# Second-pass pool sums on GpSimd, and a reordered softmax, in a hybrid pooling, gating and cross-attention block

**Profiler page.** How to read it: one execution, slowest core, us unless ns; L and a number is a source line. 1 busy time by engine, 2 the same in 40 slices (tenths; PEclk the granted TensorE clock), 3 DMA queues, 4 the chain that set the end, 5 groups by cost and what they waited for, 6 DMA issues and landing times.

```text
span 2632.5 us, 38408 instructions; the slowest of 8 cores (2609.5 to 2632.5 us)
## 1 busy us (share of the span) xinstructions
PE 2576.2 (98%) x12654; PEld 1223.8 (46%) x12654; DVE 1630.6 (62%) x2557; ACT 587.0 (22%) x1143; POOL 342.9 (13%) x419
## 2 busy tenths in 40 slices
PE   9999999899999999999998999999999999999997
PEld 4565545544444444444443444444444444444443
DVE  4644333367686677677552578438677668667655
ACT  4300334331101101111363104442110110110113
POOL 2000000150000000000051004233000000000016
PEclk9999999999999999999999999999999999999999
DMA  9889986845355445546789437215445435444543
GB/s 239 135 146 157 210 191 155 201 81 96 69 97 92 87 75 101 91 73 121 176 191 244 82 65 166 91 65 97 87 75 98 94 69 97 92 87 74 100 92 128
DMA packets 67964, 308.38 MB, mean 117 GB/s; under 512 B 7488, under 2 KB 9664, under 8 KB 46272
## 3 DMA queue, kind: packets, MB, share of 16 engines
q0 software_dynamic: 41424, 243.84, 49.7%
q1 hardware_dynamic: 26352, 62.09, 7.5%
HBM read 494.68 MB, written 26.74 MB: 198 GB/s over the span
## 4 chain that ended last, share of the span: by engine, by line
PE 91%; DMA 5%; DVE 2%; issue 1%; POOL 0%; ACT 0%; DVEq 0%; ACTq 0%; POOLq 0%; SPq 0%
PE ps L1122 55%; PE ps L866 15%; PE ps L1049 4%; PE ps L1173 4%; PE ps L1073 4%; PE ps L997 3%; PE ps L899 2%; DMA xT<-x 2%; DMA wsl<-w_o 1%; PE ps L817 1%; PE ps L833 1%; DMA wsl<-w_u 1%; DMA xst<-x 1%; PE ps L845 1%; DVE hT L1827 1%
## 5 line engine op out<-in xcount | busy, mean ns | idle before, releaser
L1122 PE MATMUL ps<-hT,wsl 128*128 128x512 bf16 x1344 | 317.5, 379 | 0.0
L1122 PE MATMUL ps<-hT,wx 128*128 128x512 bf16 x1344 | 303.8, 379 | 0.0
L1122 PE MATMUL ps<-hx,wsl 128*128 128x512 bf16 x1344 | 303.8, 379 | 0.0
L866 PE MATMUL ps<-hT,wsl 128*128 128x512 bf16 x1280 | 284.8, 383 | 2.0 <-DVE hT L1827 1.9
L1122 PEld LDWEIGHTS ps<-hx,wsl 128*128 128x128 bf16 x1344 | 131.5, 98 | 158.6
L1122 PEld LDWEIGHTS ps<-hT,wsl 128*128 128x128 bf16 x1344 | 131.5, 98 | 158.6
L1122 PEld LDWEIGHTS ps<-hT,wx 128*128 128x128 bf16 x1344 | 131.5, 98 | 158.6
L1122 PE MATMUL ps<-ym,wx 128*128 128x512 bf16 x864 | 203.3, 379 | 0.0
L866 PEld LDWEIGHTS ps<-hT,wsl 128*128 128x128 bf16 x1280 | 125.5, 99 | 155.7 <-issue 12.0
L668 POOL TENSOR_TENSOR hx<-hx 128x512 f32<-128x512 f32 x119 | 151.3, 1272 | 80.3 <-ACT hx L1217 67.9
L1122 PE MATMUL ps<-hx,wx 128*128 128x512 bf16 x672 | 158.7, 379 | 0.0
(11 more groups left out here) (218 smaller groups left out, 3336.2 us busy)
## 6 DMA issues: line engine op xcount, KB each, us to landing
wsl<-w_gate POOLq DMA_DIRECT2D x44, 1024.0 KB, 8.2
wsl<-w_up POOLq DMA_DIRECT2D x44, 1024.0 KB, 8.2
wsl<-w_down POOLq DMA_DIRECT2D x48, 768.0 KB, 6.4
xst<-x SPq DMA_DIRECT2D x96, 256.0 KB, 5.2
wsl<-w_out POOLq DMA_DIRECT2D x16, 1024.0 KB, 10.8
y<-xT SPq DMA_DIRECT2D x32, 512.0 KB, 9.0
xT<-x POOLq DMA_DIRECT2D x16, 512.0 KB, 30.1
wsl<-w_a POOLq DMA_DIRECT2D x8, 1024.0 KB, 11.9
```

The lines of the kernel that those rows point to most:

```text
L866: m = pe.matmul(ps[:, b, :], lhsT=w[:, k, cc * 128:(cc + 1) * 128], rhs=src[:, k, :], start=(k == 0), stop=(k == KC - 1))
L1122: mm = pe.matmul(ps[:, banks.bank["made", p, *what, r], :], lhsT=w[:, k, :], rhs=moving(what, m, k), start=(opens and k == 0), stop=(k == ...
```

**Starting point.**

- time, median of 3: 2633.49 us (2632.6 to 2634.55)
- the profiled execution's own time: 2634.22 us
- its span, slowest core (core 6): 2632.5 us; the cores 2609.5 to 2632.5 us
- TensorE busy: 98% of the span
- VectorE, ScalarE, GpSimd busy: 62%, 22%, 13%
- TensorE waits for the scaled probabilities, whole span: 5.5 us, 3 times, longest 2.7 us
- granted clock, 1692 to 1696 us: 0.50

**Computes.**

```python
h = rmsnorm(x); proj = h @ w_in                      # 2048 -> 3072
# mixer A: four groups of 256 channels, trailing windows w = 2, 4, 8, 16
p_g = trailing_mean(a_g, w_g) - a_g ; y_pool = (p_g @ pool_w[g]) * pool_scale
# mixer B: u * (W_s v + b), W_s 128x128 blocks of positions
x = x + concat(y_pool, y_sgu) @ w_out
h = rmsnorm(x)                                       # cross-attention, 4 heads, 256 memory tokens
s = (h @ w_q) . k * 512**-0.5 ; p = softmax(s)       # each token and head over 256 keys
x = x + (p . v) @ w_o
x = x + (silu(rmsnorm(x) @ w_gate) * (rmsnorm(x) @ w_up)) @ w_down
return rmsnorm(x)
```

**Patch.** In the second pass GpSimd makes the halo extension, the carry copy and the sums of each group, with scratch tiles of their own for each half; VectorE does the last step (scale and subtract) at the start of a later section. In the softmax, VectorE does the previous block's copy and reciprocal before this block's maximum, ScalarE scales the previous block before it makes this block's exponentials, and TensorE makes both second-pass token statistics after the second score block. ScalarE's first snapshot of a combined output panel moves forward, and two FFN normalisations follow each late output instead of one.

```diff
+            def pool_tile(g, t):                       # GpSimd
+                w = 2 ** (g + 1)
+                A = aext[t]
...
+                cy = carry[:, 2 * g:2 * g + 2, :]
+                if t == 0:
+                    gp.wait_ge(*pool_step.at("carry", 0, g, 1))
+                if g > 0:
+                    gp.wait_ge(*pool_step.at("pbf", 1, g - 1, t))
+                gp.wait_ge(*dve_out.at("a", 1, t, 2 * g))
+                gp.wait_ge(*dve_out.at("a", 1, t, 2 * g + 1))
+                step(gp.tensor_copy(out=A[:, :, 0:HALO], in_=cy), "ext", g, t)
+                if t == 0:
+                    step(gp.tensor_copy(out=cy, in_=A[:, :, T:LX]), "carry", g, t)
+                src, m, n = A, 1, 0
+                while m < w:
+                    dst = ptmp_of[t][n % 2]
+                    step(gp.tensor_tensor(out=dst[:, :, 2 * m - 1:LX], in0=src[:, :, 2 * m - 1:LX],
+                                          in1=src[:, :, m - 1:LX - m], op=ALU.add), "sum", g, t, n)
+                    src, m, n = dst, 2 * m, n + 1
...
                     add_squares_until(p, max(0, outputs_before(p, before) - 2))
+                    if p == 1 and before[0] == "wa":
+                        pool_tile(before[1], 0)
                     gp.wait_ge(*summed.at("panel", BEFORE[j]))
                     gp.wait_ge(*w_land[s].at(BEFORE[j]))
...                                                     # (the weight load is issued here)
+                if j >= NSLOT and PANELS[BEFORE[j]][0] == "wa" and SLOT_OF[PANELS[BEFORE[j]]][1] == BEFORE[j]:
+                    pool_tile(PANELS[BEFORE[j]][1], 1)
...                                                     # TensorE, score blocks
-                    late = 1 if beside("xattn", p) else 0
-                    if n - late in (0, 1):
-                        stat_tok("xattn", p, n - late)
+                    if beside("xattn", p):
+                        if n == 1:
+                            stat_tok("xattn", p, 0)
+                            stat_tok("xattn", p, 1)
+                    elif n in (0, 1):
+                        stat_tok("xattn", p, n)
...                                                     # ScalarE, output panels
+                        if t == 0 and split_panel(p, i + 1):
+                            snapshot(i + 1)
...                                                     # ScalarE, score blocks
                 for n, (hf, blk) in enumerate(SCORES):
+                    if n >= 1:
+                        p_norm(n - 1)
                     if n < 2:
                         rtok_of("xattn", p, n)
...
                     m.then_inc(*act_out.tick("s", p, hf, blk))
-                    if n >= 1:
-                        p_norm(n - 1)
...                                                     # VectorE, input projection
+                def pool_end(g, t):
+                    w = 2 ** (g + 1)
+                    dve.wait_ge(*gp_step.at("sum", g, t, g))
+                    if g > 0:
+                        dve.wait_ge(*summed.at("pm", p, t, 2 * g - 1))
+                    dve.scalar_tensor_tensor(out=pbf[t][:, :, :], in0=ptmp_of[t][g % 2][:, :, HALO:LX], scalar=1.0 / w,
+                                             in1=aext[t][:, :, HALO:LX], op0=ALU.mult, op1=ALU.subtract
+                                             ).then_inc(*pool_step.tick("pbf", p, g, t))
+                POOL_END = {("a", 1): 0, ("a", 2): 1, ("a", 3): 2, ("u", 3): 3}
                 for name, g in IN_ORDER:
+                    if p == 1 and (name, g) in POOL_END:
+                        for t in range(2):
+                            pool_end(POOL_END[name, g], t)
...
-                            pool_group(g, t)
+                            if p == 0:
+                                pool_group(g, t)
...                                                     # VectorE, score blocks
                 for n, (hf, blk) in enumerate(SCORES):
+                    if n >= 3:
+                        p_turned(n - 3)
+                    if n >= 1:
+                        p_rec(n - 1)
                     dve.wait_ge(*summed.at("s", p, hf, blk))
...                                                     # (maximum, and its scaling)
-                    if n >= 1:
-                        p_rec(n - 1)
-                    if n >= 3:
-                        p_turned(n - 3)
...                                                     # VectorE, late outputs of cross-attention
-                        for _ in range(min(len(early), 1 if len(tail) > 12 or tail.index((t, oc)) < 6 else 2)):
+                        for _ in range(min(len(early), 2)):
                             normalise(0, early.pop(0))
```

More of the change, by code:

```diff
@@ L361, in _program @@
                for i in range(2)]
+        ptmp_of = [ptmp, [room[1][:, 8 * LX + 2 * T + i * 2 * LX:8 * LX + 2 * T + (i + 1) * 2 * LX]
+                          .rearrange("p (a n) -> p a n", a=2) for i in range(2)]]
         vT = room[1][:, 12 * T:16 * T].bitcast(BF16).rearrange("p (c m) -> p c m", c=KC)
@@ L433, in _program @@
         pool_step = signal("pool_step")
+        gp_step = signal("gp_step")
         soft_act = signal("soft_act")
@@ L445, in _program, with pooled @@
         banks = Banks(known.get("banks"))
+        def pooled(p, g, t):
+            return pool_step.at("pbf", p, g, t)
         def evicted(key):
@@ L697, in add_squares_until, with step @@
                     added[p] += 1
+            def pool_tile(g, t):
+                w = 2 ** (g + 1)
+                A = aext[t]
+                def step(ins, *key):
+                    ins.then_inc(*gp_step.tick(*key))
+                    gp.wait_ge(*gp_step.at(*key))
+                if (g, t) == (0, 0):
+                    for tt in range(2):
+                        for i in range(8):
+                            gp.wait_ge(*y_stored[tt][i].at(0))
+                cy = carry[:, 2 * g:2 * g + 2, :]
[14 more added lines that the diff above has]
+                    src, m, n = dst, 2 * m, n + 1
             load_x(0, 0, 2)
@@ L852, in pool_mm @@
                 for t in range(2):
-                    pe.wait_ge(*pool_step.at("pbf", p, g, t))
+                    pe.wait_ge(*pooled(p, g, t))
                     for oc in range(2):
@@ L1344, in out_to_h, with snapshot @@
                     square(xR[:, t, oc, :], T, "xattn", p, t, oc)
+                def snapshot(i):
+                    act.wait_ge(*summed.at("product", p, "wout", i, 2))
+                    if i - 2 in SPLIT_PANELS:
+                        act.wait_ge(*out_y_added.at(p, i - 2))
+                    act.activation(out=out_y[i], in_=psum("made", p, "wout", i, 0), func=AF.Copy
+                                   ).then_inc(*act_out.tick("second", p, "wout", i))
                 for i in range(8):
                     if split_panel(p, i):
[L1348 to L1352, removed]
+                        if i > SPLIT_PANELS[0]:
+                            snapshot(i)
                         if split_panel(p, i - 1):
@@ L1652, in dve_prog @@
                             else:
-                                dve.wait_ge(*pool_step.at("pbf", p, g - 1, t))
+                                dve.wait_ge(*pooled(p, g - 1, t))
                             for cc in range(2):
```

**After the run.** Change in run time: -0.41%.

The changed kernel takes 2622.85 us (median of 5; 2619.48 us the lowest), the kernel before, timed beside it, 2632.88 us. The ratio is 0.9959 with a 95% interval of 0.9947 to 0.9971: 10 us faster, at least 7.6 us by the interval. One of the five executions took 3051 us, with four cores at a granted clock near 0.84; the ratios here, and the medians of the experiments, leave such executions out. The profiled execution took 2625.21 us; its slowest core is now core 2, where it was core 6.

The account below looks back on a forecast made before the run. TensorE, busy 98% of the span, was taken to bound the kernel. Terms 2.9 + 5.3 + 1.3 + 1.5 + 0.5 = 11.5 us, with 1 us kept back, gave 2623 us, range 2618 to 2630.

Parts of the forecast that it names:

- the score blocks: Second pass softmax: normalisation first removes TensorE's 2.69 us wait and 2.6 us of slow clock; 5.3 us saved.
- the wait at the last of them: Last score block of the second pass: TensorE's wait of 1.34 us goes too, counted as 1.3 us.
- the waits of the input projection: Second pass input projection: moving VectorE's last pool step one section later removes about 2.9 us of TensorE waits.
- a sum of 1,054 elements on GpSimd: Group 3 pool sums: estimated 2.6 us each, about 11 us for four on one half, arriving in time.
- the wait for the probabilities in the first pass: First pass softmax: the like wait of TensorE goes too, 1.5 us saved.
- the earlier FFN normalisation: FFN normalisation made earlier: perhaps 0.5 us saved.
- the snapshot of a combined output panel: ScalarE's snapshot moved forward: claimed to give nothing.
- evictions behind the last pool step: Last u section: VectorE's final pool step now delays evictions; 1 us kept back.
- its way to a loss: GpSimd's sums hold back the load behind group 3 about 5 us; late panel, halved clock, about 2636 us; slower: 0.04.

**Why the prediction was right in its total, and where its terms were off.**

The main cause of the measured 10 us is the order of work in the score blocks, ScalarE's above all. Before, the scaling of the first block's probabilities stood behind the second block's token statistics and exponentials. TensorE waited 2.7 us for it and ran at the lower clock (granted 0.50) for a while. The reciprocal that the scaling needs (L1796), the exponentials (L1383) and the scaling (L1372), kernel before, core 6:

```profile
1687.32 0.17 DVE L1796 RECIPROCAL prec<-psumd 128x2 f32<-128x2 f32 x1 [0.47 <-ACT sgt L1383]
...
1690.23 0.55 ACT L1383 ACTIVATE sgt<-ps,nmr,rtok_x 128x256 f32<-128x256 f32 x1
...
1690.77 0.90 ACT L1372 ACTIVATE hx<-sgt,prec 128x256 bf16<-128x256 f32 x2
```

VectorE had the reciprocal ready at 1687.49 us, 3.3 us before the scaling began, so at this wait ScalarE's order was what held it. The new orders of ScalarE and VectorE were only tried together. With them alone, on the kernel before, the score stretch falls from 65.33 to 60.10 us and the attention outputs from 58.10 to 56.59 us: 6.7 of the 8.7 us that the second pass gained.

The prediction put 5.3 us on the score blocks and 1.3 us on the wait at the last of them. The mechanism was right, and 5.13 + 1.52 us were measured, but the first agreement is partly luck. The time at the lower clock differed by core, so the gain of the score stretch was 4.4 to 4.9 us on five cores and 6.0 us on three. The 5.3 us came from the slowest core, one of the three: its rows showed 12 matmuls after the wait, while the block has 16, and those took 6.39 us there against 3.62 us at full clock. The mean of the eight cores hides that miss. And the second statistics, which the change also moved forward, had no part in it: with the orders alone the stretch was as short.

It put 2.9 us on the waits of the input projection, by moving the last pool step one section later. The mechanism was right, the size too small: the stretch fell by 3.95 us. The waits stand in three places, with 0.9 to 1.0 us of idle time each, but cost 1.3 us each. The chain of waits of core 2 around the first of them, before and then after (start, length, what):

```profile
1470.08 0.88 PE ps L857 x4
...
1474.07 10.74 PE ps L866 x49
```

```profile
1480.55 1.73 PE ps L897 x8
1482.28 0.89 PE ps L1002 x16
1483.17 27.63 PE ps L906 x128
```

From the first pool matmul (L857, L897) to the next panel's first (L866, L906) it was 3.99 us, and is 2.62 us. The 8 matmuls behind the wait (L962) took 0.89 us, as long as all 16 of that kind do after the change (L1002): time that the row of idle time leaves out. What the prediction did not say is that GpSimd has no part in it: with VectorE making the sums itself and only its last step moved, the projection took the same 134.80 us. Its 2.6 us for a sum of 1,054 elements on GpSimd was too much: 1.9 us were measured where VectorE did not hold it up, 2.1 to 2.2 us each, pauses included, over the four sums of the last group. It had scaled an addition of 512 elements by the length. The sums came in time all the same.

It put 1.5 us on the wait for the probabilities in the first pass. This step failed. The wait did vanish, but TensorE then waited as much longer for weights. Before, TensorE's waits between 400 and 520 us were, as means of the eight cores, 6.3 us for the w_o weights, 1.75 us for evictions at the same products and 1.5 us for the probabilities, 9.6 us in sum; after, the w_o weights alone were 9.4 us and the sum 9.8 us. TensorE's waits of core 2 there, before and then after:

```profile
PE ps L845 <- DMA wsl<-w_o: 6.1, 4, 4.0
PE ps L845 <- DVE ym L1801: 1.7, 3, 0.6
PE ps L1032 <- ACT hx L1372: 1.5, 1, 1.5
```

```profile
PE ps L885 <- DMA wsl<-w_o: 10.8, 4, 3.9
```

The other runs agree: with that wait still there, the time from the first score matmul to the first FFN matmul of the first pass was 167.5, 168.6 and 168.1 us in three kernels (means of the eight cores), and without it 166.4 to 169.3 us in five. That weights end last there is read from this and is not shown by itself, as no run sped the weights up.

It put a gain of 0.5 us on the earlier FFN normalisation. This step failed too, with the sign: the first FFN panels of the second pass grew by 2.45 us, 1.6 us on four cores and 3.3 us on the four whose clock halved. The earlier normalisations let VectorE's wide sum of two SBUF tiles start among GpSimd's last additions of squares. Each engine held the other up (the last addition took 3.13 us instead of 1.27), the sums of squares came 2.6 us after TensorE was ready for them, and it waited. Two runs show it: with one normalisation per output again the stretch took 30.12 us, and with the sum made to wait for the additions 29.80 us, against 32.55 us. So without the overlap the earlier normalisation gains 0.3 us in that stretch over the kernel before (30.10 us), and the rest of the pass is as before the change (785.71 against 785.69 us). In the first pass, where TensorE's wait for GpSimd was 0.55 us and its clock stayed at 1.00, it gained 0.26 us (30.44 to 30.18 us). The 0.5 us were about what it can give in both passes; the overlap was left out.

It put nothing on the snapshot of a combined output panel that ScalarE takes earlier. The output projection took 85.2 to 86.0 us before and 85.0 to 85.3 us after, with a wait of 0.6 us for ScalarE gone from the cores that had it: 0.3 us on average. No run isolates the snapshot, but the traces speak for it. In the five kernels with the snapshot in its old place 25 of 40 cores have a wait of 0.6 to 0.9 us for ScalarE there, and with the softmax or the pool part alone the stretch still reached 86.0 and 86.3 us. In the three kernels with the snapshot moved none of 24 cores has it.

It held back 1 us for evictions behind the last pool step, which did not show. And its way to a loss, a weight load held back by GpSimd's sums, did not come about: the load behind the sums of the last group went out some 4 us after its panel's last matmul, and no wait for weights followed in that pass.

So the terms of the second pass, 2.9 + 5.3 + 1.3 + 0.5 - 1 = 9.0 us, met 8.7 us only because the projection gave 1 us more, the evictions cost nothing and the FFN took 3 us that had not been foreseen. Errors of both signs cancelled. With the first pass the forecast was 10.5 us and the measured gain 10 us; the stages of the second pass show 8.7 of these, and the rest lies within the interval, 7.6 to 14 us. A total that fits does not show that its terms do.

**What to carry to other kernels.**

Where an engine works in order, look at what stands in front of the instruction that the bottleneck waits for, and move that; the engine need not be relieved of work. Before an engine is made faster or earlier, look at what it will then run beside: here a wide operation of VectorE on two SBUF tiles, next to GpSimd's work that TensorE waited for, cost more than the earlier start brought. A wait removed beside waits for weights may only make those longer, as in the first pass here.

**What the runs showed of the hardware.**

VectorE and GpSimd held each other up for whole instructions. Two pairs on core 2 of the changed kernel, GpSimd's last pool sum with a product of two SBUF tiles, then VectorE's wide sum with GpSimd's last addition of squares:

```profile
1552.17 2.62 POOL L731 TENSOR_TENSOR xT<-xT 128x1026 f32<-128x1026 f32 x1
1552.50 2.84 DVE L1743 TENSOR_TENSOR ym<-sgt,ym 128x512 bf16<-128x512 f32 x1
...
1791.10 3.17 DVE L1897 TENSOR_TENSOR hx<-hT 128x4096 bf16<-128x4096 bf16 x1 [0.80 <-issue]
1792.26 3.13 POOL L674 TENSOR_TENSOR hx<-hx 128x512 f32<-128x512 f32 x1
```

The product takes 0.68 us where GpSimd stands still. Here GpSimd's sum ended at 1554.79 us and the product 0.55 us behind it. The wide sum takes 2.29 us elsewhere and the addition 1.27 us; here the sum ended at 1794.27 us and the addition 1.12 us behind it. VectorE's product with one PSUM operand, at 1550.75 us beside another sum of GpSimd, kept its 0.69 us. The profile shows the hold inside the instruction's duration and not as idle time, so a raised mean is the sign to look for (852 ns against 683 ns for the products of two SBUF tiles, with the pool sums on GpSimd and on VectorE). The Trainium skill, SBUF — State Buffer, section "SBUF: two separate sides", says that the pair of ports shared by the two is held for an instruction as a whole, by a VectorE operation with two SBUF inputs or by a GpSimd operation that reads SBUF, and that the other waits. By that rule, the trace agrees: in each pair the one that started second ends 0.55 or 1.12 us behind the other, about its own length (0.68 and 1.27 us).

The same wait of 2.6 us ahead of the FFN's sums of squares came with the lower clock level on four cores (granted clock 0.50 at its lowest) and with none on the other four, where it stayed at 1.00. The wait of 2.7 us in the score blocks of the kernel before came with 0.50 on all eight cores, about twice as long on three of them as on the other five. What decides between them is open.
